# Hybrid decoder layer on eight cores: the pooling branch's rows by token transposed out of u, ScalarE's first table loaded ahead of the data, and q's first weight load moved behind the second tile

## The edit

Three things. The unit `utok` no longer multiplies: ScalarE writes a second, contiguous copy of the 128 decode columns of u (`u_s`), and TensorE transposes this copy and the last 15 prompt columns of u, four f32 transposes for a group. The unit stays in its place for group 0; for the others it comes after the first silu unit of the group before in `units_c`, and it waits until all ten u units of its group have been copied out of PSUM. ScalarE does a Square of one column before the first tile. q's first weights are asked for after GpSimd's second tile and not at the start.

```diff
 def units_u(g):
-    return [("sprev", 2 * g), ("sprev", 2 * g + 1)] + [("u", 2 * g + ib, b) for ib in range(2) for b in BL] + [("utok", g)]
+    return [("sprev", 2 * g), ("sprev", 2 * g + 1)] + [("u", 2 * g + ib, b) for ib in range(2) for b in BL]

 def units_c(g):
-    return [(x, 2 * g + ob, b) for ob in range(2) for b in BL for x in ("za", "mix")]
+    units = [(x, 2 * g + ob, b) for ob in range(2) for b in BL for x in ("za", "mix")]
+    return units[0:1] + [("utok", g + 1)] + units[1:] if g < 3 else units
...
+        u_s = [sb(f"u_s{i}", [128, 128]) for i in range(2)]
...
         def act_tile(act, i):
-            if i == 0:
-                act.wait_ge(*due("dve_const", "half"))
-            else:
-                act.wait_ge(*due("act_sq", i - 1))
+            act.wait_ge(*due("act_sq", i - 1) if i > 0 else due("act_first"))
...
         def pe_utok(pe, g):
-            wt = wslot[W_SLOT[("u", g)]]
-            w_ready(pe, "u", g)
+            for ib in range(2):
+                for b in BL:
+                    pe.wait_ge(*is_free(("u", 2 * g + ib, b)))
             bank = pe_claim(pe, ("utok", g))
-            for k in range(8):
-                pe.matmul(out=ps[:, bank, 0:256], lhsT=xnT[:, k, CS:CS + 128], rhs=wt[:, k, :], start=(k == 0), stop=(k == 7))
-            for k in range(8):
-                ins = pe.matmul(out=ps[0:15, bank, 256:512], lhsT=xnT[:, k, TP - 15:TP], rhs=wt[:, k, :], start=(k == 0), stop=(k == 7))
+            for ib in range(2):
+                u = u_[ib]
+                pe.transpose(out=ps[:, bank, 128 * ib:128 * ib + 128], in_=u_s[ib][:], identity=identf)
+                ins = pe.transpose(out=ps[0:15, bank, 256 + 128 * ib:384 + 128 * ib], in_=u[:, UP0 + 1 + TP:UP0 + 16 + TP], identity=identf)
             ins.then_inc(*tick("pe_utok", g))
...
         def act_u(act, cb, b):
                 act.activation(out=u[:, UP0:UP0 + 16], in_=ps[:, bank, 0:16], func=AF.Copy)
+                act.activation(out=u_s[cb % 2][:], in_=ps[:, bank, 16:144], func=AF.Copy)
...
         def scalar_program(act):
+            act.wait_ge(*due("dve_const", "half"))
+            act.activation(out=junk[:, 0:1], in_=mhalf[:], func=AF.Square).then_inc(*tick("act_first"))
...
         def gpsimd_program(pool):
             load_w(pool, "u", 0)
-            load_w(pool, "q", 0)
             pool.wait_ge(*due("dve_const", "half"))
             for i in range(18):
                 pool_tile(pool, i)
+                if i == 1:
+                    load_w(pool, "q", 0)
```

## The program it belongs to

```python
def mixer_layer(h, pool_prev, pos0, mlstm_run, norm_w, w_in, b_if, w_pool, pool_scale, mhln_w, w_out):
    xn = rms_norm(h, norm_w)
    proj = xn @ w_in                       # D_MODEL 1024 -> 7176
    u_a, z_a, q, k, v, o, z_b, i_pre, f_pre = jnp.split(proj, cuts, axis=-1)
    pooled, pool_rows = causal_multiscale_pool(u_a, pool_prev, pos0)   # windows 2, 4, 8, 16
    mixed = jnp.einsum('btgc,gcd->btgd', pooled..., w_pool)            # 4 groups of 256 channels
    y_a = mixed * pool_scale * silu(z_a)
    state, ht = mlstm_run(qh, kh, vh, ig, lf)                          # 4 heads of 256, chunked
    y_b = hn * sigmoid(o) * silu(z_b)      # hn: ht normalised per head
    y = jnp.concatenate([y_a, y_b], axis=-1) @ w_out
    return h + y, pool_rows, state
```

## Where the time went without the edit

| what | value |
|---|---|
| time, median of 3 runs | 749.11 us (748.2 to 749.51) |
| profiled execution, its own time | 747.42 us |
| span of its slowest core | 745.9 us (all cores 741.5 to 745.9) |
| TensorE busy | 683.6 us, 92% of the span |
| VectorE / ScalarE / GpSimd busy | 404.0 / 349.4 / 119.3 us |
| chain that ended last: TensorE's share | 82% |
| TensorE line 684 (the eight-step products), share of the chain | 43% |

### Its profile

How to read it: one execution, slowest core, us unless ns; L and a number is a source line. 1 busy time by engine, 2 the same in 40 slices (tenths; PEclk the granted TensorE clock), 3 DMA queues, 4 the chain that set the end, 5 groups by cost and what they waited for, 6 DMA issues and landing times.

```text
span 745.9 us, 15838 instructions; the slowest of 8 cores (741.5 to 745.9 us)
## 1 busy us (share of the span) xinstructions
PE 683.6 (92%) x4468; PEld 396.9 (53%) x4545; DVE 404.0 (54%) x941; ACT 349.4 (47%) x750; POOL 119.3 (16%) x319
## 2 busy tenths in 40 slices
PE   0998899998999999899999998999998799999995
PEld 0754454544544566665466664666675355445542
DVE  2774447326464266555476555466443556666653
ACT  2753233332332466565466664666554534433411
POOL 2550000000000111211221211121111212211120
PEclk9999999999999999999999999999999999999998
DMA  8999221011222452352282532452615757666522
GB/s 195 292 201 147 46 44 29 1 30 29 45 43 71 72 127 87 86 150 77 61 181 86 130 113 85 73 155 87 141 58 95 192 182 215 185 183 183 156 114 99
DMA packets 50819, 84.83 MB, mean 114 GB/s; under 512 B 4110, under 2 KB 39058, under 8 KB 50722
## 3 DMA queue, kind: packets, MB, share of 16 engines
q1 hardware_dynamic: 45266, 64.41, 28.6%
q0 software_dynamic: 5472, 19.42, 16.6%
HBM read 75.83 MB, written 27.85 MB: 139 GB/s over the span
## 4 chain that ended last, share of the span: by engine, by line
PE 82%; DVE 6%; issue 5%; ACT 3%; DMA 2%; POOL 1%; SPq 0%; ACTq 0%; DVEq 0%; POOLq 0%
PE ps L684 43%; PE ps L1274 16%; PE ps L985 5%; DMA yT<-xp 2%; PE ps L966 2%; PE ps L1116 2%; PE ps L704 2%; PE ps L1108 2%; PE ps L1155 2%; PE ps L1159 2%; PE ps L1223 1%; PE ps L552 1%; PE ps L1106 1%; DVE yT L886 1%; DVE yT L876 1%
## 5 line engine op out<-in xcount | busy, mean ns | idle before, releaser
L684 PE MATMUL ps<-xnT,wslot 128*128 128x512 bf16 (+2 forms) x1861 | 381.2, 352 | 12.9 <-ACT reg_a L1007 3.0
L684 PEld LDWEIGHTS ps<-xnT,wslot 128*128 128x128 bf16 x1920 | 170.3, 99 | 172.1 <-issue 18.5
L1274 PE MATMUL ps<-wslot,yT 128*128 128x512 bf16 x544 | 122.3, 379 | 1.8 <-DVE xnT L1290 1.0
L1199 POOL TENSOR_TENSOR stt<-stt,mhalf 128x1 f32<-128x1 f32 x68 | 37.4, 549 | 353.8 <-DVE stt L1192 353.8
L1274 PEld LDWEIGHTS ps<-wslot,yT 128*128 128x128 bf16 x560 | 53.6, 97 | 63.3 <-issue 1.1
L1181 DVE BATCH_NORM_STATS2 stt<-ps 128x6 f32<-128x256 f32 x68 | 29.2, 429 | 103.6 <-PE ps L1108 103.6
L899 DVE SCALAR_TENSOR_TENSOR yT<-ps,cst,yT 128x512 bf16<-128x512 f32 (+1 forms) x40 | 26.5, 670 | 60.8 <-ACT yT L809 59.0
L1007 ACT ACTIVATE reg_a<-ps,EX 128x256 bf16<-128x256 bf16 (+1 forms) x68 | 32.5, 477 | 56.6 <-PE ps L989 56.6
L985 PE MATMUL ps<-wslot,xnT 128*128 128x256 bf16 (+1 forms) x432 | 56.0, 272 | 2.1 <-ACT reg_t L834 1.3
L985 PEld LDWEIGHTS ps<-wslot,xnT 128*128 128x128 bf16 (+1 forms) x432 | 41.1, 97 | 16.6 <-issue 3.5
L1129 DVE SCALAR_TENSOR_TENSOR reg_a<-reg_a,EX,ps 128x514 f32<-128x514 f32 x64 | 48.0, 750 | 2.0 <-issue 1.1
(11 more groups left out here) (169 smaller groups left out, 851.4 us busy)
## 6 DMA issues: line engine op xcount, KB each, us to landing
reg_a<-sC SPq DMA_DIRECT2D x64, 256.0 KB, 3.3
C_sample<-reg_a SPq DMA_DIRECT2D x64, 256.0 KB, 2.4
wslot<-wi POOLq DMA_DIRECT2D x28, 512.0 KB, 8.3
yT<-xp SPq DMA_DIRECT2D x16, 512.0 KB, 8.7
xnT<-xp SPq DMA_DIRECT2D x16, 512.0 KB, 6.3
y_prompt<-xnT SPq DMA_DIRECT2D x16, 512.0 KB, 3.8
wslot<-wo POOLq DMA_DIRECT2D x8, 512.0 KB, 9.2
C_prompt<-reg_a SPq DMA_DIRECT2D x4, 256.0 KB, 2.8
```

The costliest lines, as they stand in the source:

```text
L684: ins = pe.matmul(out=ps[:, bank, 0:n], lhsT=wt[:, k, f0:f0 + 128], rhs=xnT[:, k, c0:c0 + n], start=(k == 0), stop=(k == 7))
L1199: pool.tensor_tensor(out=s[:, 11:12], in0=s[:, 10:11], in1=mhalf[:, :], op=ALU.pow).then_inc(*tick("pool_pow", i))
L1274: ins = pe.matmul(out=ps[:, bank, :], lhsT=yT[:, ic, c0:c0 + 128], rhs=wt[:, o0:o0 + 512], start=(ic == 0), stop=(ic == 15))
```

## On the chip

The kernel now needs 0.69% less time.

The changed kernel takes 743.97 us (median of 6 runs, 743.52 to 744.2), the kernel before 749.18 us: a ratio of 0.9931 with a 95% interval of 0.9921 to 0.9942, so 5.2 us less. The prediction was 744.3 us.

The account below looks back on a forecast made before the run. Bound by token tiles' arrival until about 20 us, then TensorE, except VectorE's gates and pooling around 68 to 81 us. Rows 3.3 plus start 1.5 made 4.8 us, giving 744.3 us, 8 times in 10 between 741.0 and 748.0.

Parts of the forecast that it names:

- group 0's unit: Group 0's row transposes: no gain, since TensorE next waits for VectorE, whose gate step at 80.52 us carries the chain.
- the work of a unit: One group's rows: 1.84 us of products replaced by 0.41 us of transposes, less some 0.3 us waiting, leaving about 1.1 us.
- the rows were counted at 3.3 us: Transposed rows in groups 1 to 3: about 1.1 us saved three times, 3.3 us, passing through later waits for VectorE's pooling.
- the start was counted at 1.5 us: First tiles: q's later load brings the chain's tile 2 to 3 us earlier; 1.5 us counted, as q's bytes must land.
- The table load: Before the first tile: loading the table early takes 1.28 us off that tile only, which has slack, so nothing gained.
- The feared other side: First q product: q's weights land in 18 us or more, not 8.3; TensorE stalls some 5 us, giving about 751 us.

## Afterwards

### Why the prediction came out right, and which of its steps did not

**The outcome and its cause.** The kernel became 5.2 us faster, 743.97 against 749.18 us, and the prediction said 744.3. The cause is the rows by token, which TensorE now transposes out of u and no longer multiplies: with the transposes alone, the table load and q's load left where they were, the kernel took 0.9935 of the time before (4.9 us less), with everything 0.9931. Some 2.5 us of that is TensorE's work in groups 1 to 3; the rest is most likely clock that the slowest cores no longer lose.

**Right: the rows are worth something in groups 1 to 3 and nothing in group 0.** The prediction put group 0's unit in slack, since TensorE then waits for VectorE's gates. With group 0 by products again the ratio was 0.9941 against 0.9931, so its transposes bring no gain of their own that can be told from the spread, and putting the products back saves nothing. It did not foresee that the clock falls there too: from 64 to 76 us it was granted at 0.86 on 10 of the 16 profiled cores whose group 0 is transposed, and at 1.00 on all 40 whose group 0 is not. Most of that falls into time that is waited away: from the last tile's gate product to the first mixing it is 43.6 us with the transposes in group 0 and 43.5 us with the products back.

**Right in kind, a little high in size: the work of a unit.** The prediction took off 1.84 us of products, added 0.41 us of transposes and 0.3 us of waiting, and reached 1.1 us a group. The trace shows 0.83 us: from the end of u's products to the mixing 2.39 us before and 1.56 us after. The new path is 0.61 us for ScalarE's last copy, 0.24 us of hand-over and 0.63 us for the transposes; only the copy had a price near this one. Cores that keep their clock behind 181 us, with like clock at the gates, confirm it: from the third gate step (TensorE's last step before the pooling groups, near 81 us) to the last mixing it is 162.4 to 162.5 us before (cores 0, 2, 3), 159.8 us with the transposes in all groups and the old start (core 1), 160.5 us with them in groups 1 and 2 alone (cores 0, 3, 7). That is 2.7 us for three units and 2.0 for two.

**The failed term: the rows were counted at 3.3 us and brought 4.9 (3.6 to 6.2).** The step at fault takes the work saved on one core's chain for the time that the kernel saves; TensorE's clock is at nothing in the sum. The metric is the slowest of eight cores, and before the change the slowest cores also lost clock. Where TensorE waits (2.43 to 2.81 us at 181 us; 1.08 and 1.38 us around 355 us), the granted clock drops to the lower level (1.2 GHz) on some cores and not on others, though their waits are alike. A core that drops behind 181 us needs 164.1 us from the third gate step to the last mixing where its neighbours need 162.5, some 1.6 us. With the products in place, 8 of 16 profiled cores dropped at both places; with the transposes, in any group or all of them, none of 40 did. Counting two later places as well (near 460 and 590 us), the slow cores of the kernel before dropped three times and the others once; with the whole change no core dropped more than twice. The test was to put the transposes into part of the groups: group 3's unit alone brought 2.4 us, though cores with like clock gained only 0.7 to 1.0 us from it (162.6 and 162.7 us from the third gate step to the last mixing, 163.4 and 163.6 before), and the units of groups 1 and 2 together brought 2.2 us for 2.0 us of work. In the profile with group 3's unit no core dropped more than twice; with those of groups 1 and 2 two cores still dropped three times, and they were its slowest. So by difference some 1.5 us of group 3's gain is clock that the slowest cores no longer lose. Both gains are known only to about 0.9 us, so the size is an estimate.

The Trainium skill, page "TensorE: Matmul & The Clock Gate", Part 1, section "What's actually happening", says that the window in which the clock gate watches activity is free-running and does not reset when a kernel starts, and that the point where the clock first rises varies for that reason. No run here shows that window; what the traces show fits it at later places too: in one execution of the kernel before, three cores dropped behind 181 us and five, with like waits, did not.

**The failed term on the other side: the start was counted at 1.5 us and brought 0 to 1.3.** With the early table load and q's later load alone the ratio was 0.9991 (0.9982 to 1.0001). The prediction itself said that q's bytes still have to land, and then credited half of the lead all the same. The trace shows where it goes: the first of four tiles comes 1.4 us earlier, the second 3.3, the third 1.9, the fourth 0.2, and TensorE, started earlier but with waits between its tiles, is slower in its first 512-column products (2.37 us for seven against 1.67; the rows show a granted clock of 1.00 in both, so why is open). At the next transposes it is 0.1 us behind. The table load was rightly given nothing.

**So the total was right by two errors that largely cancel:** 1.6 us too little for the rows (4.9 against 3.3), about 0.8 us too much for the start (0.7 by the ratio against 1.5). That it came within 0.4 us is luck.

**The feared other side** was that q's weights land so late that TensorE stalls for 5 us. They landed 10.7 us after they were asked for, at about 21 us, and q's first product started at 23.30 us without a wait, 2.2 us earlier than before.

**Left open:** why a core drops at one place and not at another. Whether group 3's unit removes the second drop by the time that it saves or by the shorter wait just ahead of it (1.08 us, before 1.38) was not tried; that it does is seen in the profiles; that the units of groups 1 and 2 also part the two drops was not expected, and which shifts do so was not tried either. Nor was the unit's new place run apart from its new work: no kernel had the products at the later place. Each kernel was profiled in one execution, on eight cores.

### What to carry to other kernels

When several cores run the same program and the slowest one is the metric, look at the granted clock of every core at each wait of TensorE: the slow cores may differ from the fast ones only in where the clock dropped, and work taken out between two such waits can be worth more than its own duration (2.4 us for 0.7 to 1.0 us here). Moving one load behind others changes who waits first, not when all the bytes are in; count as gain only what is left at the first step that needs all of them (here nothing of a lead of 3.3 us). A result that is wanted in the other orientation is cheaper transposed from what is already there than multiplied again (0.63 against 1.84 us here), but the transposes then wait for the copy out of PSUM, so a unit that needs no such copy belongs between.

### What the runs showed of the hardware that was not expected

- Behind waits of TensorE of 2.43 to 2.81 us, and of 1.08 and 1.38 us a few us apart, the clock dropped to the lower level on 3 of 8 cores (a granted clock of 0.88 from 176 to 190 us, 0.93 from 345 to 368 us), while the other five kept full clock (1.00 in both) through waits of 2.43 to 2.65 us and of 1.08 and 1.39 us.
- Four f32 transposes with 128 columns of output follow one another at 0.11 us each on the chain, once the first has taken 0.30 us.
- A wait of TensorE that stood at 2.43 us on most cores of the kernel before (for ScalarE's copies around VectorE's pooling, near 181 us) stood at 2.15 to 2.37 us with the start alone, at 2.15 us with the whole change and at 1.86 us with the rows alone; behind the waits of 1.86 us no core dropped. Why the wait differs was not tried.
